# A two-tile transformer kernel: the second tile's MLP and even projections moved beside the first tile's expert gathers

## What was changed

The first tile alone goes through the MLP, the even projections, attention and the first search. The second tile's MLP and even projections read the same weights again: 6 units of its first MLP matrix beside the first tile's second attention, 26 behind the first tile's query projection, and the second MLP matrix, two norms, 24 even units, the indexer and its selection in a new stage `late_tile`, among rounds of the first tile's gathers. The 80 `ada` products move from the MLP to the first attention (48), the gated projections and output (23) and the second MLP matrix (9). Core of the diff:

```diff
+    elif _n == "ukv":
+        hidden = [FIRST0["mlp1"] + u for u in range(32)]
+        USED += [("ukv", _from, 5), ("m1a", hidden[:2], 0), ("m1b", hidden[2:6], 0)]
...
+    if _n == "pq00b":
+        USED += [("m1c", hidden[6:], 0), ("mlp2x", [FIRST0["mlp2"] + u for u in range(32)], 0),
+                 ("ein2x", [FIRST0["ein2"] + u for u in range(12)], 0),
+                 ("einx", [FIRST0["ein"] + e for e in EIN_ORDER], 0), ("ukvx", [FIRST0["ukv"], FIRST0["ukv"] + 1], 0)]
...
-        BESIDE = {(0, 0): (0, 0, 0), (0, 1): (2, 6, 6), (1, 0): (2, 5, 6), (1, 1): (2, 5, 6)}
+        BESIDE = {(0, 0): (0, 0, 0), (0, 1): (1, 2, 3), (1, 0): (2, 5, 6), (1, 1): (2, 5, 6)}
...
-            project("mlp1", lambda k: chunk(N, k), chunks=n_at(1))
+            project("mlp1", lambda k: toks(N, k, 0), cols=P, chunks=n_at(1))
...
-                    m = mm(psL[:, j // 4, 0:S], w[:, k * P:(k + 1) * P], chunk(Z, (j % 4) * 8 + k),
+                    m = mm(psL[:, j // 4, 0:P], w[:, k * P:(k + 1) * P], toks(Z, (j % 4) * 8 + k, 0),
...
-            project("ein2", lambda k: chunk(N, k), chunks=n_at(3))
+            project("ein2", lambda k: toks(N, k, 0), cols=P, chunks=n_at(3))
...
                     if kind == "dsa0":
-                        for h in range(2 * a, 2 * a + 2):
...
+                        hidden_unit(2 + a)
...
+            def late_tile():
+
+                pe.wait_ge(hid_taken, 32)
+                for j in range(32):
+                    o = j // 4
+                    w = weights_at(pe, "mlp2x", j)
...
+                    m.then_inc(unit_done, 1)
+                    if j % 8 == 7:
+                        rows(1)
...
+                rows(1)
+                for u in range(24):
+                    w = weights_at(pe, "ein2x" if u < 12 else "einx", u % 12)
...
+                    if u % 6 == 5:
+                        rows(1)
...
+                if (l, T) == (0, 0):
+                    pe.wait_ge(turn_taken, turns[0])
+                    for f in range(6, 32):
+                        hidden_unit(f)
                 rows(NROUND)
                 begin(l * NT + T)
...
             even(0)
-            rows(1)
+            late_tile()
             even(1)
...
                     if kind == "nsa":
                         beside_nsa(a)
+                        for o in range(16 + 3 * a, 19 + 3 * a):
+                            ada_unit(o % ARING, o, (o // ARING + 1) * 16)
...
-            def square_and_ada(j, i):
+            def square(j, i):
...
-                for a in range(j * 3 // 2, (j + 1) * 3 // 2):
-                    ada_unit(a % ARING, i * 12 + 16 + a, (i * 3 + 4 + a // ARING + 1) * 16)
...
+            def late_tile():
+
+                for o in range(8):
+                    dve.wait_ge(unit_done, UNIT0["mlp2x"] + 4 * o + 4)
+                    tt(toks(X, o, 1), beside[o % 2][:, 0:P], toks(X, o, 1), ALU.add).then_inc(x1_taken, 1)
+                    if o % 2:
+                        rows(1)
+                two_norms(1, ss1_ready, 0, rv1_ready, rstd1_ready, 0, (psS[:, 0, 0:P], psS[:, 1, 0:P]), n1_ready)
+                rows(3)
...
+                for h in range(8):
+                    index_added(h)
+                select(1)
...
                 if g == 0:
-                    select(1)
                     search(l, T, 0, 0)
```

More of the change, by code:

```diff
@@ L48 @@
           ("pq11a", 8, 8), ("pq11b", 8, 8)]
+EIN_ORDER = [4, 5, 10, 11, 6, 7, 8, 9, 0, 1, 2, 3]
+FIRST0, _u = {}, 0
+for _n, _a, _b in STREAM:
+    FIRST0[_n] = _u
+    _u += _a
 USED = []
 for _n, _a, _b in STREAM:
+    _from = [FIRST0[_n] + u for u in range(_a)]
     if _n == "in2b":
-        USED += [("in2b", 18, 18), ("lru", 2, 16), ("in2c", 10, 10)]
-    elif _n != "lru":
[L56 to L62, removed]
+        USED += [("in2b", _from[:18], 18), ("lru", [FIRST0["lru"], FIRST0["lru"] + 1], 16), ("in2c", _from[18:], 10)]
+    elif _n == "ein":
+        USED.append((_n, [FIRST0["ein"] + e for e in EIN_ORDER], _b))
+    elif _n == "ukv":
+        hidden = [FIRST0["mlp1"] + u for u in range(32)]
+        USED += [("ukv", _from, 5), ("m1a", hidden[:2], 0), ("m1b", hidden[2:6], 0)]
+    elif _n != "lru":
+        USED.append((_n, _from, _b))
+    if _n == "pq00b":
+        USED += [("m1c", hidden[6:], 0), ("mlp2x", [FIRST0["mlp2"] + u for u in range(32)], 0),
+                 ("ein2x", [FIRST0["ein2"] + u for u in range(12)], 0),
+                 ("einx", [FIRST0["ein"] + e for e in EIN_ORDER], 0), ("ukvx", [FIRST0["ukv"], FIRST0["ukv"] + 1], 0)]
+UNIT0, OUT0, SOURCE = {}, {}, []
+_o = 0
+for _n, _from, _b in USED:
+    UNIT0[_n], OUT0[_n] = len(SOURCE), _o
+    SOURCE += _from
+    _o += _b
+UNITS = len(SOURCE)
 N_OUT = {n: b for n, _, b in USED}
[L64 to L69, removed]
 ZQ, ZKC, ZVC, ZKS, ZVS, ZKW, ZVW, ZG, ZXR, ZGR, ZGA, ZGB = 0, 4, 6, 8, 9, 10, 11, 12, 13, 21, 29, 37
@@ L296, in build @@
         sig_ready, hsq_ready, pair_ready = sem("sig_ready"), sem("hsq_ready"), sem("pair_ready")
+        hid_taken, x1_taken, e1_taken = sem("hid_taken"), sem("x1_taken"), sem("e1_taken")
+        sq1_ready, ss1_ready, rv1_ready, rstd1_ready, n1_ready = (
+            sem(n) for n in ("sq1_ready", "ss1_ready", "rv1_ready", "rstd1_ready", "n1_ready"))
+        ck1_sq, ck1_ss, ck1_rstd, ck1_ready, k1_ready = (
+            sem(n) for n in ("ck1_sq", "ck1_ss", "ck1_rstd", "ck1_ready", "k1_ready"))
         ckv_sq, ckv_ss, ckv_ready = sem("ckv_sq"), sem("ckv_ss"), sem("ckv_ready")
@@ L346, in score, with hidden_of, hidden_at, hidden_bank @@
             return psS[:, m, 0:w] if kind in LATE else (psL if m else psS)[:, n % 2, 0:w]
-        EIN_BESIDE = [[1, 2], [3], [4, 5, 6], [7, 8]]
+        EIN_BESIDE = [[2], [3], [4, 5], [6, 7]]
         def ein_bank(u):
-            return psL[:, 2 + u % 2 if u < 4 else 3 - u % 2, 0:S]
-        def index_scores(h):
-            return psL[:, 2 + h % 2, 0:S], zu(29 + h)
+            return psL[:, 2 + u % 2 if u < 4 else 3 - u % 2, 0:P]
+        def hidden_of(f):
+            return toks(Z, f if f < 20 else f + 4, 1) if f < 24 else toks(AT, f - 24, 1)
+        def hidden_at(f):
+            return ("m1a", f) if f < 2 else ("m1b", f - 2) if f < 6 else ("m1c", f - 6)
+        def hidden_bank(f):
+            return psL[:, 3 - f % 2, 0:P] if f < 6 else beside[f % 2][:, 0:P]
         def spread(n, j, of):
@@ L436, in _ @@
             sp.dma_start(con[:, first:], cons[:, first:]).then_inc(con_in, 16)
-            def unit(j, i):
-                g = i * WRING + j
-                if not isinstance(g, int) or g >= WRING:
+            for g in range(UNITS):
+                if g >= WRING:
                     sp.wait_ge(unit_done, g - WRING + 1)
[L443 to L465, removed]
+                sp.dma_start(wring[g % WRING][:], weights[SOURCE[g]]).then_inc(landed[g % WRING], 16)
             def of_tile(t, c, n, T):
@@ L672, in attention @@
                     ein_unit(0)
+                    ein_unit(1)
                     pe.wait_ge(turn_taken, turns[0])
@@ L675, in attention @@
                     latent_values()
+                    hidden_unit(0)
+                    hidden_unit(1)
                 for a, jb in enumerate(js):
@@ L840, in turn_values @@
                 pe.wait_ge(lam_exp, 1)
[L841 to L845, removed]
+                turn([(psT[:, h * P:(h + 1) * P], toks(Z, EVB + h, 0)) for h in range(4)])
             def ein_unit(u):
@@ L871, in _ @@
             pe.wait_ge(pt_copied, 20)
-            turn([(psT[:, T * P:(T + 1) * P], toks(Z, EWI, T)) for T in range(NT)])
+            turn([(psT[:, 0:P], toks(Z, EWI, 0))])
+            ein_unit(8)
             ein_unit(9)
@@ L891, in latent_values @@
                 w = weights_at(pe, "ukv", 1)
[L892 to L897, removed]
+                pe.wait_ge(out_taken, OUT0["ukv"] + 3)
+                for k in range(2):
+                    m = mm(psL[:, 2, 0:512], toks(Z, ECKV + k, 0), w[:, k * 512:(k + 1) * 512], k == 0, k == 1)
@@ L899, in _, with hidden_unit @@
+                m.then_inc(unit_done, 1)
+            def hidden_unit(f):
+                w = weights_at(pe, *hidden_at(f))
+                if f < 2:
+                    pe.wait_ge(out_taken, OUT0["ukv"] + 4 + f)
+                elif not 6 <= f < 8:
+                    pe.wait_ge(hid_taken, f - 1)
+                for k in range(KC):
+                    m = mm(hidden_bank(f), w[:, k * P:(k + 1) * P], toks(N, k, 1), k == 0, k == KC - 1)
+                m.then_inc(unit_done, 1)
             pe.wait_ge(out_taken, OUT0["ukv"] + 2)
@@ L900, in _ @@
             pe.wait_ge(li_relu, 2)
-            pe.wait_ge(turn_taken, 5)
+            pe.wait_ge(turn_taken, turns[0])
[4 more added lines that the diff above has]
+                    w = weights_at(pe, "mlp2x", j)
+                    if j % 4 == 0 and o >= 2:
+                        pe.wait_ge(x1_taken, o - 1)
+                    for k in range(KC):
```

(171 more changed lines are left out.)

99 lines of the change are left out of this document (45 added, 54 removed).

## The program it belongs to

```python
def second_block(x, c, ...):
    c_act = jax.nn.silu(c)
    for layer in range(DEPTH_2):
        mod = (c_act @ ada_w[layer] + ada_b[layer])[:, None, :]
        sh1, sc1, g1, sh2, sc2, g2 = jnp.split(mod, 6, axis=-1)
        h = rmsnorm(x, norm_mix[layer]) * (1.0 + sc1) + sh1
        if layer % 2 == 0:
            ...
            y = even_mixer(h, ...)
        else:
            ...
            y = odd_mixer(h, ...)
        x = x + g1 * y
        h = rmsnorm(x, norm_ffn[layer]) * (1.0 + sc2) + sh2
        x = x + g2 * peer_ffn(h, ...)
    return rmsnorm(x, norm_final)
```

## The kernel as it stood

| | before |
|---|---|
| median of 3 runs | 2279.31 us (2278.95 to 2284.41) |
| profiled execution | 2277.31 us, span 2275.6 us |
| busy PE / DVE / ACT / POOL | 74% / 69% / 17% / 49% of the span |
| chain that ended last | PE 34%, DMA 24%, DVE 22%, POOL 11%, issue 8% |
| DMA | 760.31 MB; gathers 587.27 MB with the `ada` loads, weights 164.97 MB with the other plain loads |
| weight units | 311 |

### Profiler output for the unedited kernel

The page is one execution under the profiler, slowest core; times in us unless marked ns, Lnnn a source line. Parts: engine busy times, 40 slices in busy tenths (PEclk is TensorE's granted clock), DMA queues, the critical chain, the costliest instruction groups (busy, mean ns, idle before and its releaser), DMA issues.

```text
span 2275.6 us, 23284 instructions
## 1 busy us (share of the span) xinstructions
PE 1680.6 (74%) x7212; PEld 1162.2 (51%) x7212; DVE 1559.6 (69%) x3446; ACT 384.7 (17%) x1016; POOL 1110.4 (49%) x1124
## 2 busy tenths in 40 slices
PE   8999999999998256776585677666577866255566
PEld 6887878888878123552273346326345632111112
DVE  3254426644257999779966967987597798977775
ACT  2115201100132122210112211011221201100001
POOL 1000002210001577677755775675567577677774
PEclk9999999999999688897887889788878989576668
DMA  8842349987436999999999999999999999999997
GB/s 290 288 148 84 111 130 352 377 317 245 130 111 228 351 382 395 409 409 409 374 393 409 360 398 409 409 391 378 409 351 407 409 409 380 384 409 409 409 410 291
DMA packets 213804, 760.31 MB, mean 334 GB/s; under 512 B 23096, under 2 KB 30020, under 8 KB 213572
## 3 DMA queue, kind: packets, MB, share of 16 engines
q0 software_dynamic: 161280, 587.27, 66.4%
q1 hardware_dynamic: 47312, 164.97, 20.4%
q10 hardware_dynamic: 5108, 6.77, 0.9%
HBM read 757.86 MB, written 3.43 MB: 335 GB/s over the span
## 4 chain that ended last, share of the span: by engine, by line
PE 34%; DMA 24%; DVE 22%; POOL 11%; issue 8%; ACT 1%; DVEq 0%; SPq 0%; ACTq 0%
PE psL L511 28%; DMA W<-experts_v,crow 16%; POOL W L502 11%; DVE W L1092 8%; DMA W<-experts_u,crow 6%; DVE Z L1004 3%; PE psO L511 2%; DMA wring<-weights 1%; PE psT L511 1%; PE psS L511 1%; DVE Z L1010 1%; DVE N L1004 1%; DVE bias L1564 1%; DVE bias L1567 1%; DVE mx L1204 1%
## 5 line engine op out<-in xcount | busy, mean ns | idle before, releaser
L1092 DVE SCALAR_TENSOR_TENSOR W<-W,psL 128x1024 f32<-128x1024 f32 x512 | 611.1, 1217 | 197.8 <-DMA W<-experts_u,crow 193.0
L502 POOL DMA_INDIRECT W<-experts_u,crow x512 | 538.2, 1051 | 407.8 <-DVE crow L1007 187.7
L502 POOL DMA_INDIRECT W<-experts_v,crow x512 | 521.0, 1018 | 246.9 <-issue 135.7
L511 PE MATMUL psL<-W,con 128*128 128x512 f32 x604 | 350.7, 718 | 223.1 <-DMA W<-experts_v,crow 159.8
L511 PE MATMUL psL<-N,wring 128*128 128x256 f32 x1744 | 395.1, 388 | 12.2 <-DVE N L1004 6.1
L511 PEld LDWEIGHTS psL<-N,wring 128*128 128x128 f32 x1744 | 336.2, 194 | 65.7 <-issue 16.9
L1004 DVE SCALAR_TENSOR_TENSOR Z<-W,crow,Z 128x1024 f32<-128x1024 f32 x246 | 315.6, 1283 | 51.4 <-DMA W<-experts_v,crow 45.1
L511 PE MATMUL psL<-W,relrow 128*128 128x512 f32 x444 | 260.1, 721 | 117.5 <-DMA W<-experts_v,crow 113.1
L511 PEld LDWEIGHTS psL<-W,con 128*128 128x128 f32 x604 | 124.5, 224 | 418.4 <-issue 312.7
L484 POOL DMA_DIRECT2D W<-ada x96 | 51.0, 532 | 487.8 <-DVE W L1256 478.1
L511 PEld LDWEIGHTS psL<-W,relrow 128*128 128x128 f32 x444 | 91.2, 224 | 263.0 <-issue 232.0
(11 more groups left out here) (234 smaller groups left out, 1517.7 us busy)
## 6 DMA issues: line engine op xcount, KB each, us to landing
wring<-weights SPq DMA_DIRECT2D x311, 512.0 KB, 6.6
W<-ada POOLq DMA_DIRECT2D x96, 512.0 KB, 6.9
W<-experts_u,crow POOLq DMA_INDIRECT x512, 7.9
W<-experts_v,crow POOLq DMA_INDIRECT x512, 7.9
rel_copies<-rel_rows ACTq DMA_DIRECT2D x1, 2304.0 KB
bias<-rel_copies ACTq DMA_DIRECT2D x1, 1536.0 KB, 10.5
X<-x_dram ACTq DMA_DIRECT2D x1, 1024.0 KB, 5.5
bias<-rel_copies ACTq DMA_DIRECT2D x1, 768.0 KB, 6.5
```

The lines of the kernel that those rows point to most:

```text
L502: pool.indirect_dma_start(W[:, slot * D:(slot + 1) * D], None, experts_u if kind == "u" else experts_v, bass.IndirectOffsetOnAxis(ap=idx[: ...
L511: return pe.matmul(o, l, r, start=first, stop=last)
L1092: dve.scalar_tensor_tensor(out=row, in0=row, scalar=1.0, in1=hps, op0=ALU.mult, op1=ALU.mult, accum_out=dots[:, col:col + 1]).then_inc(row ...
```

## Expected

TensorE was taken to set the time before the first gather, the DMA engines from about 735 us on. Earlier gathers, second weight reading and new gaps summed to -115 + 100 + 25 = +10 us, about 2288 us, range 2245 to 2325.

## On the chip

The edit cost 0.9% of the run time.

The changed kernel takes 2302.7 us (median of 9 runs, 2296.7 to 2308.5) against 2281.5 us for the kernel before, timed beside it; the ratio is 1.009, 95% interval 1.0074 to 1.0107. It is slower by 0.9%. One of the ten runs of the kernel before took 6353.2 us and is not in the ratio.

What follows compares the result with a forecast made beforehand.

Steps and rivals of the forecast that it cites:

- Halving the columns ahead of the gathers: MLP and even projections before the first gather: half the columns removed, saving about 145 us; extra work beside short attention costs about 5.
- The adaptive-weight products: First attention: 48 products of 1.22 us each move to VectorE, which stands in the softmax chain, costing an estimated 25 us.
- The strongest way: Attention absorbs the products and the late tile keeps DMA engines full: -40 us, 2240 us; any faster outcome had 0.40.
- The gathers begin some 115 us earlier: Start of the gather phase: net of the column saving, the products and the extra attention work, some 115 us earlier.
- The second reading of the weights: Gather phase: 84 units of 512 KB, 44 MB, cost 108 us at 409 GB/s, only about 8 fitting into idle DMA time.
- new gaps: Second tile's search, norms and top-64 selection: fewer rows beside the search and rows held up, an estimated 25 us of DMA gaps.

## Review

### Why the prediction was right

It said that the gathers would begin some 115 us earlier and that the gather phase would grow by slightly more, ending near 2288 us and slightly slower, in a range of 2245 to 2325 us. The time was 2302.7 us, ratio 1.009 (1.0074 to 1.0107): the direction and the mechanism held, and the loss was about twice the forecast. The direction was no sure call: it had 0.47 for slower and 0.40 for faster, as the terms nearly cancel, and a gather phase some 10 us shorter in the sum would have turned it.

- *Halving the columns ahead of the gathers gives about 145 us, less 5 for extra work beside the short attention.* It gave 138, the extra work included. From the start of the MLP to the first even unit the kernel took 126.6 us instead of 230.9 (-104.3), and from there to the first gather 126.2 instead of 160.1 (-33.9). The 512 instructions of the first MLP matrix took 59.7 us instead of 112.5.
- *The adaptive-weight products cost 25 us beside the first attention.* The MLP started 22.1 us later. Moved alone into the kernel before, the products cost 25 us (ratio 1.0108); with the 48 beside the attention narrowed to 16 columns in the changed kernel, the time fell to 2281.5 us (ratio 1.0009), and the first gather came 21.9 us sooner. VectorE was busy for only 23 of 57 us there before the change, but it stands inside the softmax chain: TensorE's waits for its scaled softmax weights went from 4.0 to 16.6 us, and with the narrowed products back to 5.4. The strongest way that the prediction saw to a faster kernel, the attention absorbing the products and the late tile keeping the DMA engines full, for 2240 us, is ruled out in both halves: with the products narrowed the kernel came out level, not 40 us faster.
- *The gathers begin some 115 us earlier.* 116.1 us: 610.9 instead of 727.0 us.
- *The second reading of the weights costs 108 us less 8 that fit into idle DMA time, and new gaps cost 25.* This sum, 125 us, is the term that was too small: the time from the first gather to the end grew from 1548.6 to 1689.6 us, by 141.0. The DMA engines' mean rate over that phase was 390 GB/s before (604 MB in 1548.6 us) and 384 after. At the old rate the extra 44 MB alone are about 113 us, so on balance nothing of them fitted into idle DMA time, and the fall of the rate is the other 28.

The main cause of the measured outcome is that the weights of the second tile are read again in a phase in which the DMA engines are already full. From 620 to 680 us these loads and the gathers share 409 GB/s about evenly, and the phase from the first gather to the end grows by 141 us, about what the halved columns win ahead of it (138); the 22 us that the moved products cost are then about the whole loss. Leaving those 84 loads out brought 2255.9 us (ratio 0.9895), faster than before the change, while leaving out three quarters of the matmuls in 82 of these units and keeping the loads brought only 2296.4 us (ratio 1.0081). Loads and these matmuls left out together brought 2206.0 us (ratio 0.9676). By these ratios the second tile's units cost 94 us: 44 come back with the loads alone, and the other 50 only if the matmuls go too, since TensorE, busy for 39 of 40 us (740 to 780 us) once the loads are gone, is the next limit.

The rest of the loss was not taken apart. Even without those loads and matmuls, the phase from the first gather to the end took 1596.0 us, 47 more than before. What fits it is the order of the work: the selection in the late tile (the new stage with the second tile's units) and the second tile's search keep VectorE busy for 18 to 19 of 20 us at a time, with too few rows to take beside them, and the DMA engines fall to 207 GB/s around 910 us and 159 GB/s around 1110 us. This is not shown to be all of the 47 us. Giving four rounds of rows back to the search raised the latter to 279 GB/s, but left 57 GB/s at the end of the late tile and a slower kernel, at 2310.6 us.

So the balance reads: 138 us won ahead of the gathers, 22 paid for the products, 141 paid behind them. Without the products' cost the change would be even, as the run with narrowed products shows (ratio 1.0009, 0.9999 to 1.0019).

### What to carry to other kernels

Splitting a batch to start a bandwidth-bound phase sooner means reading shared weights twice; if the second reading falls into that very phase, its bytes at the full DMA rate have to be set against the time won, and the two can be equal. An engine's free time is not free if the engine stands in a dependency chain: 59 us of products (48 of 1.22 us) on a half-idle VectorE cost 22 us. Work that sets buffers free, here the rounds of rows, is a reserve that keeps the DMA engines fed while another engine is busy for long. There is only so much of it: four rounds moved from the late tile to the search closed 16 us of DMA gaps there and opened 28 us in the late tile.

### What the runs showed of the hardware

Loads of 64 KB to 16 partitions, put among the gathers, made each gather packet slower. With the 84 late loads shortened to 16 rows a packet took 191 ns, and the DMA engines showed a share of 1.03 at 315 GB/s; in the changed kernel it took 146 ns at 409 GB/s. With three quarters of the late matmuls left out as well, one execution shows both: 199 ns from 640 to 672 us with short loads among the gathers, and 146 ns from 684 to 692 us without any. Short loads are not the only thing that does so. With the late loads left out, the gathers from 740 to 780 us landed in 5.3 to 5.8 us, and a packet took 170 ns (72.7% x 16 x 40 us / 2732) at 250 GB/s. A busy DMA share is thus no proof of full rate; the GB/s beside it has to be read too.

Full 512 KB weight loads had no such effect: in the changed kernel weights and gathers together moved 409 GB/s from 620 to 680 us, and gathers alone 410 GB/s from 2000 to 2040 us, with 146 ns a packet in both. The page "DMA: Bandwidth & Descriptors" of the Trainium skill gives, under "Specifications", a fabric ceiling of 435 GB/s and, as half of what a memory stack gives two cores, an HBM limit of about 358 GB/s for a core. The 409 GB/s of this kernel, which runs on one core, lie between the two figures, and the measurement decides.
